# Three products side by side after a norm, attention stages one unit further apart, and value tiles inside the attention

## The chip, the core and the metric

The kernel runs on one core of one Trainium2 chip. The metric is the device time of one execution in microseconds; lower is better. All times are medians of executions, or single profiled executions where that is said. TensorE (PE) is the matmul engine, with its weight loads shown apart as PEld; VectorE is DVE, ScalarE is ACT, GpSimd is POOL, and SyncE (SP) only issues DMAs here.

## What is computed

Two transformer stacks of two layers each run one after the other on 256 tokens of width 1024; the first also carries 256 context tokens, so most of its products are 512 columns wide (in its last layer, behind the context's keys and values, only 256). Everything is float32.

```python
# first block, per layer
x  = ffn_sublayer(x, m, 0, ...); xc = ffn_sublayer(xc, mc, 0, ...)
h  = mod_norm(x, m, 1, g);       hc = mod_norm(xc, mc, 1, g)
u  = h @ w_in[l]                      # conv, pool and q, k, v channels
uc_kv = hc @ w_in[l][:, OFF_K:]       # last layer: keys and values alone
y  = concat([gated_conv, multiscale_pool, neighbourhood_attention]) @ w_out[l]
x  = x + m[:, 5, None] * y
x  = ffn_sublayer(x, m, 2, ...)       # swiglu between two products
# second block, per layer
proj = rmsnorm(x, norm_mix) @ w_in    # three attentions and 24 tiles of gates
o_a = swa_sink_attention(...); o_b = stick_breaking_attention(...); o_c = moba_attention(...)
merged = g0 * (o_a @ w_branch[0]) + g1 * (o_b @ w_branch[1]) + g2 * (o_c @ w_branch[2])
x = x + merged @ w_out
u = causal_depthwise_conv(rmsnorm(x, norm_ffn) @ w_up, conv_w, conv_b)
x = x + (silu(u_a) * u_v) @ w_down
```

## The kernel before

**Units.** Every large product is cut into units: one tile of 128 output channels, 8 (in some phases 6) tiles of 128 inputs deep, over 256 or 512 token columns. There are 612 units. A weight tile of 128x1024 is loaded by an SP DMA into one of four slots (`raw`), ACT copies it rounded into `w_hi` (line 821), and DVE subtracts to get the rest, `w_lo` (line 1086). A unit is then three matmuls for each k: hi by hi, lo by hi and hi by lo, all accumulated in PSUM, so 24 matmuls for 8 k. ACT and DVE prepare the weights of unit t+3 in the step of unit t (`split_ahead`, `AHEAD` = 3), and the slot of unit t+4 is free only when unit t is done (`acc_done`). DVE raises `lo_done` after each `w_lo`.

**Order.** Each engine has its own program, written by hand, and they meet in semaphores. Phases follow one another: a norm, `glu` (or `conv_glu` in the second block) and `residual` in turn for the three thirds of each feed-forward, `store` and `fill` for the input projections, `branch` and then `residual` on `merged`. Within a step of `conv_glu` ACT does, for each unit, the split, then a scaled copy out of PSUM (line 896), and Silu (926); DVE does the split, two tap additions that read PSUM (1178, 1182; the second raises `acc_free`, after which the bank may be written again), and for every second unit a product (1188). PE may start the first unit of the next step of four when `acc_free` says that two of the last four banks are read, and the second unit only when all four are (line 1740 and the lines below it).

**Joint start.** At the first step of a phase whose moving operand comes from a norm (`H_hi`, `H_lo`) or from a glu (`G_hi`, `G_lo`), PE runs two units side by side (lines 1701 to 1727): for each k the three matmuls of unit 0, then those of unit 1, so that the wait for the next k is paid for by two units' work. It waits first for `lo_done` of both weight tiles. A phase on `merged` has no joint start. In some feed-forward phases of the first block (`quads`) PE also computes modulation vectors in every step of four units: eight matmuls (line 1645) at the place of unit 1, which DVE copies to SBUF (1108), and four transposes (1659) at the place of unit 3.

**Attention.** While the units of `fill` run, the attention jobs are laid between them by a table of ticks, one unit to a tick (`block1_items`, `block2_items`). A job has four stages: `scores` (PE, then mask and maximum on DVE, exponentials on ACT), `weights` (DVE scales the exponentials, line 1396), `turn` (PE transposes them, 1919; ACT copies them back, 1017), `values` (PE, 1944) and `out` (DVE, 1402 and 1404). `turn_v` transposes value tiles, `rope` rotates query and key tiles. Every engine walks the same list of items, and within a tick they stand in the order of `IN_TICK`, with the fill unit (its weight split on ACT and DVE, and its copy out of PSUM on ACT) last.

Of the kernel before, what the change touches and what calls it, by code (L numbers as in the profile page):

```python
# [40 lines left out]
KD = D // P  # L41
# [16 lines left out]
Y_JOINT = 3  # L58
SLOTS = 4
# [61 lines left out]
def build_program(nc, x, c, ctx, c_ctx, w_mod, b_mod, norm_g, ffn_w_in, ffn_w_out, w_in, conv_w, pool_w,  # L121
# [318 lines left out]
    for layer in range(DEPTH):  # L440
# [33 lines left out]
    for layer in range(DEPTH):  # L474
# [3 lines left out]
                    tiles=tuple(range(SWA_TILES, N_QKV + N_GATE)), layer=layer)  # L478
# [53 lines left out]
    def block1_items(at_):  # L532
# [5 lines left out]
        parts = 2 if two else 1  # L538
        for q in range(at_["fill"].n):
            for part in range(parts):  # L540
                at(q * parts + part, "unit", (q, part, parts))
        for j in range(6):
            at(j // 3, "bias", j)
        for j in range(4):
            at(3 + 2 * j if two else j, "turn_v", j)
# [10 lines left out]
        end = at_["fill"].n * parts  # L556
        at(end - 3 if two else end - 1, "conv_in", None)
# [11 lines left out]
    def block2_items(at_):  # L569
# [7 lines left out]
        for tick, tiles in ((0, (4,)), (1, (0, 1)), (2, (2, 3)), (16, (18, 19)), (18, (22, 23)), (20, (20, 21)), (22, (24, 25))):  # L577
# [5 lines left out]
        for tick, j in ((1, 0), (11, 1), (13, 2), (23, 3), (25, 4)):  # L583
            at(tick, "turn_v", j)
        jobs = [new_job("swa", pair, 0, layer) for pair in range(4)]
        for m, j in enumerate(jobs):
            add_job(at, j, 3 + 2 * m, 1, 2, 3)
        sb = []
        for pair in range(4):
# [3 lines left out]
            at(12 + pair, "sb_scores", z)  # L593
            at(16, "sb_log", z)
            at(18 + pair, "sb_remain", z)
            at(20 + pair, "sb_values", z)
            at(20 + pair, "sb_out", z)
# [4 lines left out]
        for i, tick in enumerate((41, 43, 48)):  # L602
# [209 lines left out]
    def _(act):  # L812
# [157 lines left out]
        def act_unit(at_, q, part, parts):  # L970
# [4 lines left out]
            if part == parts - 1:  # L975
                f = ph.more["tiles"][q]
                src = bank[q % 2][:, 0:ph.width]
                act.wait_ge(acc_done, ph.start + q + 1)
                if at_["block"] == 1:
                    scale = SCALE if 8 <= f < 12 else 1.0  # L980
                    act.activation(U[:, f, 0:ph.width], src, ACT.Copy, scale=scale).then_inc(acc_free, 1)
# [1073 lines left out]
```

## Time and profile before

| | us |
|---|---|
| median of three runs | 2860.37 |
| lowest and highest of them | 2858.37 and 2863.17 |
| the profiled execution | 2863.48 |
| its span from the first to the last instruction | 2861.6 |
| PE busy in it | 2686.3 (94%) |
| DVE, ACT, POOL busy | 1456.5, 1111.2, 425.8 |
| mean granted TensorE clock | 0.972 of full |

The profiled execution took 2863.48 us, 1.9 us more than its span, and 3.1 us more than the median. PE is busy nearly all the time and the chain that ended last runs over PE for 82% of the span, so only two things can move the time: what PE has to do, and how long it stands still between matmuls. The waits of PE tell the second. DVE and ACT have spare time on average, but in the stages that are 256 columns wide a unit takes less time on PE, while the split of its weights takes the same.

### The profile page before, as it was taken

How to read it: one execution, taken by the hardware profiler on the slowest of the kernel's cores; microseconds unless marked ns; L12 is line 12 of the kernel's file. 1: busy time of each engine (PE TensorE's matmuls, PEld its weight loads, DVE VectorE, ACT ScalarE, POOL GpSimd, SP SyncE). 2: the span in 40 equal slices, each digit the busy share in tenths (PEclk: the TensorE clock that was granted, in tenths of full speed). 3: DMA queues.
4: the chain of work that ended last, by engine and by line, in shares of the span. 5: the costliest groups of instructions: out<-in, count | busy, mean ns of one | idle time of the engine just before them, and what ended most of it. 6: DMA issues, size and time to landing. Idle time of an engine off the chain costs nothing.

```text
span 2861.6 us, 43017 instructions
## 1 busy us (share of the span) xinstructions
PE 2686.3 (94%) x16586; PEld 2309.4 (81%) x16586; DVE 1456.5 (51%) x2031; ACT 1111.2 (39%) x1686; POOL 425.8 (15%) x399
## 2 busy tenths in 40 slices
PE   4999999999999999999999899889999999998998
PEld 2777877777777777777877799888889998888998
DVE  3332325465333334333355655566567776656776
ACT  2222223343222233222233444445546554554554
POOL 3100003034001012000030210210012120002111
PEclk8999999999999999999999999999999999999999
DMA  8555443215444434454323356533555654355563
GB/s 256 173 178 171 125 129 111 67 53 161 148 146 148 148 120 160 125 172 122 87 81 90 110 157 182 149 111 111 146 164 155 183 164 125 112 150 159 158 180 111
DMA packets 653894, 400.46 MB, mean 140 GB/s; under 512 B 11898, under 2 KB 614954, under 8 KB 653610
## 3 DMA queue, kind: packets, MB, share of 16 engines
q1 hardware_dynamic: 651914, 395.01, 45.6%
q0 software_dynamic: 1824, 3.29, 0.7%
q8 instruction: 108, 1.77, 0.3%
q14 instruction: 48, 0.39, 0.0%
HBM read 397.21 MB, written 1.05 MB: 139 GB/s over the span
## 4 chain that ended last, share of the span: by engine, by line
PE 82%; DVE 8%; ACT 5%; issue 2%; POOL 1%; DMA 1%; SPq 0%; DVEq 0%; ACTq 0%; POOLq 0%
PE psum L1754 17%; PE psum L1755 17%; PE psum L1756 17%; PE psum L1720 4%; PE psum L1721 4%; PE psum L1722 4%; PE psum L1838 3%; PE psum L1839 3%; PE psum L1840 3%; PE psum L1645 2%; DVE w_lo L1086 2%; ACT w_hi L821 2%; ACT probs L1004 1%; PE psum L1901 1%; PE psum L1678 1%
## 5 line engine op out<-in xcount | busy, mean ns | idle before, releaser
L1086 DVE TENSOR_TENSOR w_lo<-raw,w_hi 128x1024 fp32r<-128x1024 f32 x609 | 791.2, 1299 | 709.1 <-ACT w_hi L821 708.1
L821 ACT ACTIVATE w_hi<-raw 128x1024 fp32r<-128x1024 f32 x609 | 639.7, 1053 | 497.9 <-PE psum L1756 341.8
L1754 PE MATMUL psum<-H_hi,w_hi 128*128 128x256 f32 (+1 forms) x2112 | 714.4, 338 | 12.6 <-POOL H_lo L1545 11.6
L1755 PE MATMUL psum<-H_hi,w_lo 128*128 128x256 f32 (+1 forms) x2112 | 707.1, 335 | 0.0
L1756 PE MATMUL psum<-H_lo,w_hi 128*128 128x256 f32 (+1 forms) x2112 | 706.6, 335 | 0.0
L1754 PEld LDWEIGHTS psum<-H_hi,w_hi 128*128 128x128 f32 x2112 | 402.7, 191 | 77.4 <-issue 25.1
L1756 PEld LDWEIGHTS psum<-H_lo,w_hi 128*128 128x128 f32 x2112 | 402.8, 191 | 40.8
L1755 PEld LDWEIGHTS psum<-H_hi,w_lo 128*128 128x128 f32 x2112 | 403.1, 191 | 37.6
L1535 POOL TENSOR_TENSOR G_lo<-g,G_hi 128x512 f32 (+3 forms) x132 | 140.9, 1067 | 1433.4 <-ACT G_hi L877 1123.1
L1838 PE MATMUL psum<-H_hi,w_hi 128*128 128x256 f32 (+1 forms) x960 | 298.2, 311 | 0.0
L1839 PE MATMUL psum<-H_hi,w_lo 128*128 128x256 f32 (+1 forms) x960 | 283.4, 295 | 0.0
L1840 PE MATMUL psum<-H_lo,w_hi 128*128 128x256 f32 (+1 forms) x960 | 283.3, 295 | 0.0
L1754 PE MATMUL psum<-G_hi,w_hi 128*128 128x512 f32 (+1 forms) x792 | 266.6, 337 | 0.0
L1755 PE MATMUL psum<-G_hi,w_lo 128*128 128x512 f32 (+1 forms) x792 | 266.2, 336 | 0.0
L1756 PE MATMUL psum<-G_lo,w_hi 128*128 128x512 f32 (+1 forms) x792 | 266.1, 336 | 0.0
L1838 PEld LDWEIGHTS psum<-H_hi,w_hi 128*128 128x128 f32 x960 | 184.9, 193 | 26.8 <-issue 22.0
L1198 DVE SCALAR_TENSOR_TENSOR X<-psum,modv,X 128x256 f32<-128x256 f32 x192 | 85.4, 479 | 211.4 <-PE psum L1756 138.8
L1839 PEld LDWEIGHTS psum<-H_hi,w_lo 128*128 128x128 f32 x960 | 185.2, 193 | 6.6 <-issue 3.4
L1840 PEld LDWEIGHTS psum<-H_lo,w_hi 128*128 128x128 f32 x960 | 185.0, 193 | 4.1
L877 ACT ACTIVATE G_hi<-g 128x512 f32 (+3 forms) x88 | 50.9, 579 | 352.8 <-DVE g L1170 352.8
L1720 PE MATMUL psum<-H_hi,w_hi 128*128 128x512 f32 (+1 forms) x352 | 131.1, 372 | 42.0 <-POOL H_lo L1588 32.4
L874 ACT ACTIVATE sil<-psum 128x512 f32<-128x512 f32 (+1 forms) x88 | 47.8, 544 | 313.9 <-PE psum L1756 227.8
(188 smaller groups left out, 3716.3 us busy)
## 6 DMA issues: line engine op xcount, KB each, us to landing
raw<-ffn_w_in SPq DMA_DIRECT2D x176, 512.0 KB, 3.9
raw<-w_in SPq DMA_DIRECT2D x148, 512.0 KB, 3.7
quad_ring<-w_mod SPq DMA_DIRECT2D x66, 1024.0 KB, 6.7
raw<-w_up SPq DMA_DIRECT2D x88, 512.0 KB, 3.9
raw<-ffn_w_out SPq DMA_DIRECT2D x64, 512.0 KB, 4.0
raw<-w_out SPq DMA_DIRECT2D x32, 512.0 KB, 3.8
raw<-w_down SPq DMA_DIRECT2D x32, 512.0 KB, 3.9
raw<-ffn_w_out SPq DMA_DIRECT2D x32, 384.0 KB, 3.4
```

Of the source, the lines that this page charges most:

```text
L821: act.activation(w_hi[:, slot, :], raw[:, slot, :], ACT.Copy).then_inc(hi_done, 1)
L1086: dve.tensor_tensor(w_lo[:, slot, :], raw[:, slot, :], w_hi[:, slot, :].bitcast(F32), ALU.subtract).then_inc(lo_done, 1)
L1535: pool.tensor_tensor(lo[:, 2 * i + e, 0:width], g32[:, e, 0:width], hi[:, 2 * i + e, 0:width].bitcast(F32), ALU.subtract).then_inc(g_lo_do ...
L1720: pe.matmul(o, wh, xh[:, k, 0:width], start=k == 0, stop=False)
L1721: pe.matmul(o, wl, xh[:, k, 0:width], start=False, stop=False)
L1722: ins = pe.matmul(o, wh, xl[:, k, 0:width], start=False, stop=k == kk - 1)
L1754: pe.matmul(o, wh, xh[:, k, 0:width], start=k == 0, stop=False)
L1755: pe.matmul(o, wl, xh[:, k, 0:width], start=False, stop=False)
L1756: ins = pe.matmul(o, wh, xl[:, k, 0:width], start=False, stop=k == kk - 1)
L1838: pe.matmul(o, wh, xh[:, k, 0:ph.width], start=k == 0, stop=False)
L1839: pe.matmul(o, wl, xh[:, k, 0:ph.width], start=False, stop=False)
L1840: ins = pe.matmul(o, wh, xl[:, k, 0:ph.width], start=False, stop=k == KD - 1)
```

## The change

Four things change. First, the joint start takes three units instead of two (`JOINT` = 3), also where the moving operand is `merged`, and waits for three weight tiles. Second, in the second block's attentions the stages of a job are spread: `turn` and `values` one tick later, in the last attention (moba) `weights` too, with ropes and `turn_v` moved along; one tick more lies between the first attention and the second. Third, in the last layer of the first block the queries are stored before the attention (a new `store` phase of four units, 256 wide) and the value tiles move into the fill (four units, 512 wide, as two half units each), so that the attention there has 16 ticks instead of 12. Fourth, its jobs are placed further apart in that list. No matmul is added or removed.

```diff
+JOINT = 3
...
         if last:
-            gemm("store", 8, KD, 512, plain_source(w_in[layer], 1536), moving="h", dst="U", f0=12)
+            gemm("store", 4, KD, S, plain_source(w_in[layer], 1024), moving="h", dst="U", f0=8, scale_first=True)
+            gemm("store", 4, KD, 512, plain_source(w_in[layer], 1536), moving="h", dst="U", f0=12)
...
-        tiles = ((8, 9, 10, 11) if last else (16, 17, 18, 19)) + (6, 7, 0, 1, 4, 5, 2, 3)
-        fill = gemm("fill", 12, KD, width, tile_source(w_in[layer], tiles), moving="h", dst="U", tiles=tiles)
+        tiles = (16, 17, 18, 19, 6, 7, 0, 1, 4, 5, 2, 3)
+        fill = gemm("fill", 12, KD, width, tile_source(w_in[layer], tiles), moving="h", dst="U", tiles=tiles,
+                    widths=(512,) * 4 + (width,) * 8)
...
-                add_job(at, j, 2 + 5 * m // 4, 1, 2, 3)
+                late = m < 7
+                add_job(at, j, 2 + 12 * m // 7, 1, 2 + late, 3 + late)
...
-            add_job(at, j, 3 + 2 * m, 1, 2, 3)
+            add_job(at, j, 3 + 2 * m, 1, 3, 4)
...
-            add_job(at, j, 24 + 4 * m, 1, 2, 3)
+            add_job(at, j, 25 + 4 * m, 2, 3, 4)
...
-                    joint = first and ph.kind != "branch" and moving_wait(ph, 0) and m in ("h", "g")
+                    joint = first and ph.kind != "branch" and moving_wait(ph, 0) and m in ("h", "g", "merged")
                     if joint and u == 0:
 
-                        pe.wait_ge(lo_done, t + 2)
+                        pe.wait_ge(lo_done, t + JOINT)
                         if m == "g":
 
-                            pe.wait_ge(acc_free, ph.start - 2)
+                            pe.wait_ge(acc_free, ph.start - (2 if ph.more["seg"] is not None else 1))
...
-                            order = [(v, k) for v in range(2) for k in range(kk - 2)] + \
-                                    [(v, k) for k in range(kk - 2, kk) for v in range(2)]
+                            order = [(v, k) for v in range(JOINT) for k in range(kk - 2)] + \
+                                    [(v, k) for k in range(kk - 2, kk) for v in range(JOINT)]
                         else:
-                            at_least(pe, acc_free, ph.start)
-                            order = [(v, k) for k in range(kk) for v in range(2)]
+                            at_least(pe, acc_free, ph.start - (1 if m == "merged" else 0))
+                            order = [(v, k) for k in range(kk) for v in range(JOINT)]
...
-                    if joint and u == 1:
+                    if joint and u < JOINT:
                         continue
```

The tables of ticks move more than these lines say. Two places show what stands in a row on an engine. The first is PE at the first feed-forward phase, from the last matmul of the joint start on; `quad_ring` holds the modulation weights, `mod_rows` what DVE copied. Before:

```order
L1722 MATMUL psum<-H_lo,w_hi 128x512
L1645 MATMUL psum<-quad_ring_65,c_pad 32x512 x4
L1645 MATMUL psum<-quad_ring_66,c_pad 32x512 x4
L1754 MATMUL psum<-H_hi,w_hi 128x512
L1755 MATMUL psum<-H_hi,w_lo 128x512
L1756 MATMUL psum<-H_lo,w_hi 128x512
...
L1659 MATMUL psum<-const,mod_rows 128x128 x4
```

The same place on PE, after (line numbers are 8 higher there):

```order
L1730 MATMUL psum<-H_lo,w_hi 128x512
L1653 MATMUL psum<-quad_ring_65,c_pad 32x512 x4
L1653 MATMUL psum<-quad_ring_66,c_pad 32x512 x4
L1667 MATMUL psum<-const,mod_rows 128x128 x4
L1762 MATMUL psum<-H_hi,w_hi 128x512
L1763 MATMUL psum<-H_hi,w_lo 128x512
```

Unit 2, which stood between the eight modulation matmuls and the transposes of their result, is now part of the joint start ahead of them. The second place is DVE in the sliding-window attention of the second block, from one job's mask (line 1358) to the next one's. Before:

```order
L1358 SCALAR_TENSOR_TENSOR psum<-psum,const 128x2x384
L1361 TENSOR_REDUCE neg_max<-psum 128x2
L1369 TENSOR_TENSOR neg_max<-neg_max,sink 128x4
...
L1086 TENSOR_TENSOR w_lo<-raw,w_hi 128x1024
L1382 TENSOR_TENSOR row_sum<-row_sum,sink_e 128x4
L1385 RECIPROCAL row_inv<-row_sum 128x4
L1396 TENSOR_SCALAR probs<-probs,row_inv 128x256 x2
L1402 CAST O_hi<-psum 128x256
L1404 TENSOR_TENSOR O_lo<-psum,O_hi 128x256
```

The same stretch of DVE, after:

```order
L1366 SCALAR_TENSOR_TENSOR psum<-psum,const 128x2x384
L1369 TENSOR_REDUCE neg_max<-psum 128x2
L1377 TENSOR_TENSOR neg_max<-neg_max,sink 128x4
...
L1410 CAST O_hi<-psum 128x256
L1412 TENSOR_TENSOR O_lo<-psum,O_hi 128x256
L1094 TENSOR_TENSOR w_lo<-raw,w_hi 128x1024
L1390 TENSOR_TENSOR row_sum<-row_sum,sink_e 128x4
L1393 RECIPROCAL row_inv<-row_sum 128x4
L1404 TENSOR_SCALAR probs<-probs,row_inv 128x256 x2
L1094 TENSOR_TENSOR w_lo<-raw,w_hi 128x1024
```

The two output instructions of a job moved from behind the `weights` of the next job to ahead of the weight split in that job's `scores` tick; the rest of DVE's row between two masks is the same.

## Rows read from the trace of the kernel before

**Rows 1.** Waits of PE, whole span: total us, times, longest.

```profile
PE psum L1720 <- POOL H_lo L1588: 32.4, 12, 4.7
...
PE psum L1754 <- POOL H_lo L1545: 11.6, 4, 3.4
```

**Rows 2.** Timeline, first glu: start, duration; modulation matmuls, unit 2, transposes, DVE.

```profile
80.91 1.03 PE L1645 MATMUL psum<-quad_ring,c_pad 128*32 128x512 f32 x6
81.87 0.50 PE L1754 MATMUL psum<-H_hi,w_hi 128*128 128x512 f32 x1
...
87.46 0.27 PE L1659 MATMUL psum<-const,mod_rows 128*128 128x128 f32 x1
...
82.14 0.69 DVE L1108 COPY mod_rows<-psum 128x512 f32<-128x512 f32 x1
```

**Rows 3.** Timelines of PE and DVE where a residual starts behind a glu.

```profile
2204.13 0.28 PE L1756 MATMUL psum<-H_lo,w_hi 128*128 128x256 f32 x1
2204.25 0.28 PE L1720 MATMUL psum<-G_hi,w_hi 128*128 128x256 f32 x1
...
2204.07 1.22 DVE L1086 TENSOR_TENSOR w_lo<-raw,w_hi 128x1024 fp32r<-128x1024 f32 x1
```

**Rows 4.** Timelines of DVE, ACT and PE in the first steps of conv_glu.

```profile
2234.27 0.48 DVE L1178 SCALAR_TENSOR_TENSOR sil<-psum,vecs,sil 128x255 f32<-128x255 f32 x1 [4.41 <-ACT sil L896]
...
2239.43 0.43 DVE L1188 TENSOR_TENSOR g<-g,sil 128x256 f32<-128x256 f32 x1
...
2233.67 0.57 ACT L896 ACTIVATE sil<-psum,vecs 128x256 f32<-128x256 f32 x1 [5.07 <-PE psum L1722]
2234.14 1.05 ACT L821 ACTIVATE w_hi<-raw 128x1024 fp32r<-128x1024 f32 x1
...
2171.77 0.28 PE L1756 MATMUL psum<-H_lo,w_hi 128*128 128x256 f32 x1
2172.47 0.39 PE L1754 MATMUL psum<-H_hi,w_hi 128*128 128x256 f32 x1 [0.42 <-DVE g L1182]
```

**Rows 5.** Timelines of PE and DVE where the residual on merged starts.

```profile
2117.20 0.28 PE L1754 MATMUL psum<-H_hi,w_hi 128*128 128x256 f32 x1
...
2121.42 1.52 DVE L1086 TENSOR_TENSOR w_lo<-raw,w_hi 128x1024 fp32r<-128x1024 f32 x1 [1.80 <-ACT w_hi L821]
```

**Rows 6.** First block's last attention: chain of work and POOL's timeline behind its norm.

```profile
1487.43 1.27 POOL H_lo L1588
...
1497.01 3.71 POOL L1588 TENSOR_TENSOR H_lo<-T,H_hi 128x512 fp32r<-128x512 f32 x2
```

**Rows 7.** Waits of PE from 1534 to 1631 us, that attention and its end.

```profile
PE psum L1901 <- ACT probs L1004: 3.7, 4, 2.0
PE psum L1944 <- issue: 3.3, 2, 1.8
PE psum L1678 <- DVE w_lo L1086: 3.1, 1, 3.1
```

**Rows 8.** Waits of PE from 1871 to 2083 us, the second block's first attention stage.

```profile
PE psum L1919 <- DVE probs L1396: 8.8, 8, 1.8
PE psum L1872 <- ACT U L983: 2.3, 1, 2.3
PE psum L1864 <- DVE rope_t L1322: 0.9, 1, 0.9
```

**Rows 9.** Timeline of DVE there: two masks in a row, and an output between them.

```profile
1906.50 0.97 DVE L1358 SCALAR_TENSOR_TENSOR psum<-psum,const 128x768 f32<-128x768 f32 x1 [0.70 <-PE psum L1901]
...
1914.02 0.41 DVE L1402 CAST O_hi<-psum 128x256 fp32r<-128x256 f32 x1
...
1915.94 0.96 DVE L1358 SCALAR_TENSOR_TENSOR psum<-psum,const 128x768 f32<-128x768 f32 x1
```

**Rows 10.** Windows behind two equal waits: busy us (instructions) by engine, PEclk is the granted clock.

```profile
2399.40:2402.80 3.40, 3.40 (x17) 2.75 (x18) 2.02 (x4) 0.77 (x1) 0.00 (x0) 0.50 0.79 225
1904.80:1908.20 3.40, 3.40 (x29) 2.90 (x30) 2.67 (x4) 0.81 (x1) 0.00 (x0) 1.00 0.80 225
```

More of the change, by code:

```diff
@@ L477, in build_program @@
         fill = gemm("fill", N_QKV - SWA_TILES + N_GATE, KD, S, plain_source(w_in_2[layer], SWA_TILES * P), moving="h", dst="U2",
-                    tiles=tuple(range(SWA_TILES, N_QKV + N_GATE)), layer=layer)
+                    tiles=tuple(range(SWA_TILES, N_QKV + N_GATE)), widths=(S,) * (N_QKV - SWA_TILES + N_GATE), layer=layer)
         plan.append(("attend", dict(block=2, layer=layer, streams=1, fill=fill)))
@@ L537, in at @@
             ticks.setdefault(tick, []).append((what, arg))
-        parts = 2 if two else 1
+        tick = 0
+        last_of = {}
         for q in range(at_["fill"].n):
+            parts = at_["fill"].more["widths"][q] // S
             for part in range(parts):
-                at(q * parts + part, "unit", (q, part, parts))
+                at(tick, "unit", (q, part, parts))
+                tick += 1
+            last_of[at_["fill"].more["tiles"][q]] = tick - 1
+        end = tick
         for j in range(6):
@@ L544, in block1_items @@
         for j in range(4):
-            at(3 + 2 * j if two else j, "turn_v", j)
+            at(3 + 2 * j, "turn_v", j)
         jobs = []
@@ L554, in block1_items @@
             else:
-                add_job(at, j, 2 + 5 * m // 4, 1, 2, 3)
-        end = at_["fill"].n * parts
-        at(end - 3 if two else end - 1, "conv_in", None)
+                late = m < 7
+                add_job(at, j, 2 + 12 * m // 7, 1, 2 + late, 3 + late)
+        at(last_of[5] + 2, "conv_in", None)
         at(end, "conv_out", None)
@@ L582, in block2_items @@
         at(1, "swap", None)
-        for tick, j in ((1, 0), (11, 1), (13, 2), (23, 3), (25, 4)):
+        for tick, j in ((4, 0), (11, 1), (14, 2), (25, 3), (28, 4)):
             at(tick, "turn_v", j)
@@ L600, in block2_items @@
             j["first"] = m == 0
-            add_job(at, j, 24 + 4 * m, 1, 2, 3)
-        for i, tick in enumerate((41, 43, 48)):
+            add_job(at, j, 25 + 4 * m, 2, 3, 4)
+        for i, tick in enumerate((42, 44, 48)):
             at(tick, "sigmoid", i)
@@ L976, in act_unit @@
                 f = ph.more["tiles"][q]
-                src = bank[q % 2][:, 0:ph.width]
+                width = ph.more["widths"][q]
+                src = bank[q % 2][:, 0:width]
                 act.wait_ge(acc_done, ph.start + q + 1)
                 if at_["block"] == 1:
-                    scale = SCALE if 8 <= f < 12 else 1.0
-                    act.activation(U[:, f, 0:ph.width], src, ACT.Copy, scale=scale).then_inc(acc_free, 1)
+                    act.activation(U[:, f, 0:width], src, ACT.Copy).then_inc(acc_free, 1)
                 elif f < N_QKV:
@@ L1830, in pe_unit @@
             t = ph.start + q
+            width = ph.more["widths"][q]
             xh, xl = (H_hi, H_lo) if at_["block"] == 1 else (H2_hi, H2_lo)
@@ L1836, in pe_unit @@
                 wh, wl = (w[:, t % SLOTS, k * P:k * P + P] for w in (w_hi, w_lo))
-                o = bank[q % 2][:, 0:ph.width]
-                pe.matmul(o, wh, xh[:, k, 0:ph.width], start=k == 0, stop=False)
-                pe.matmul(o, wl, xh[:, k, 0:ph.width], start=False, stop=False)
-                ins = pe.matmul(o, wh, xl[:, k, 0:ph.width], start=False, stop=k == KD - 1)
+                o = bank[q % 2][:, 0:width]
+                pe.matmul(o, wh, xh[:, k, 0:width], start=k == 0, stop=False)
+                pe.matmul(o, wl, xh[:, k, 0:width], start=False, stop=False)
+                ins = pe.matmul(o, wh, xl[:, k, 0:width], start=False, stop=k == KD - 1)
             if part == parts - 1:
```

12 lines of the change are left out of this document (6 added, 6 removed).

## The prediction

> **What bounds the kernel now.** I read the waits of PE first, then the timeline at each place where PE stands still. PE is busy 94% of the span and the change neither adds nor removes a matmul, so the time can move only by how long PE waits and by which of its two clock levels it has. Two groups of waits are what the change aims at. Where a phase follows a norm, PE waits 32.4 us in all for `H_lo` (12 times), and 11.6 us at the product on `merged` [rows 1]. The reader should see in the timelines that each of those 12 is one wait for the first k, after which the joint start hardly stops: more units side by side can't shorten it. In the attentions PE waits mostly for `weights` [rows 8].
>
> The scale of everything is the unit. Matmuls 256 wide follow one another every 0.12 us [rows 3], so a unit of 24 takes 2.9 us; 512 wide, 5.6 us [rows 2]. The split of one unit's weights takes 1.05 us on ACT and then 1.22 on DVE [rows 3, 4]. In a 256-wide stage that leaves little.
>
> **The joint start of three: what it takes.** Four terms, all losses.
>
> (a) *Modulation vectors.* PE's eight modulation matmuls end at 81.9, DVE copies their result from 82.14 to 82.83, and the transposes of it came at 87.46, because unit 2 lay between [rows 2]. The order now puts them directly behind. PE could go on at 81.87 and goes on at 82.89: 1.0 us. Nine phases have these vectors: 9 x 1.0 = +9.2. The bounds are 0.7 (the copy alone) and 1.5 (where DVE has residual sums ahead of it).
>
> (b) *The third weight tile.* A residual behind a glu starts at 2204.25; the third tile's `w_lo` ends at 2204.07 + 1.22 = 2205.29 [rows 3]. Its split can't come sooner, since its slot is freed by the unit before last. PE waits 1.1 us: six times in the second block. In the first block's 256-wide layer the chain is shorter by the taps; between 0 and 1.1, I take 0.8, three times. 6 x 1.1 + 3 x 0.8 = +9. A 512-wide unit hides it. Waits for `G_lo` in the short third disappear, 2 x 0.7: -1.4.
>
> (c) *The readers' backlog.* Three units now end almost together, and only one 2.9 us unit follows before PE wants banks back; the second unit of the next step wants all four banks read. Work it for `conv_glu`, from T, when PE leaves the joint start. Unit 0 ended at T-0.5. ACT copies it (0.57), DVE does two taps (2 x 0.48, with gaps 1.0), then `w_lo`, the taps of unit 1 (they end at T+3.2), `w_lo`, taps, a product of 0.43, `w_lo`, taps of unit 3 [rows 4]. From the copy's end that is 4 x 1.0 + 3 x 1.22 + 0.43 = 8.1 us, less 0.1 at each hand-over inside DVE: T+7.7. PE wanted unit 5 at T+5.8: +2.0. That PE really stands at this wait shows in the trace, once, behind a norm: 0.70 instead of 0.12 between two matmuls, released by a late tap [rows 4]. There a Silu table load lies in the chain as well, and I count 2.5. Four thirds at 2.0, two at 2.5: +13. For the first block's 256-wide layer the chain has no taps: splits of 1.22, a product of 0.43 and ACT's copies give +1.0, three times: +3. If ACT and DVE overlapped wholly this term would be 0, and it can't exceed twice.
>
> (d) *Merged.* PE now waits until the third `w_lo` ends, 2121.42 + 1.52 = 2122.94, where it used to start at 2117.20 [rows 5]. Then 72 matmuls run without a stop, half of them slow. That ends where the three units ended before, within 1 us: 0.
>
> What it gives: two norms behind which a later `H_lo` was waited for, -1.6.
>
> **The last layer of the first block.** The new 256-wide store uses `H_lo` faster than it comes. The last two take 3.71 us together, against 1.27 for one that runs alone [rows 6], and are done 1.8 us after PE could use them. The phase boundary then costs the backlog of (c) again, four copies and three splits, +2.5. In the attention itself 3.7 + 3.3 + 3.1 = 10.1 us of waits [rows 7] plus 0.16 for each restart of PE (0.58 lost in rows 4 for a wait of 0.42) could go. Two stay: the second `scores` behind the first's exponentials, 0.9, and the `w_lo` at the end, which stands behind `conv_in` on DVE as before, 3.5. Gain 5.9, loss 4.2: -1.7.
>
> On the slow `H_lo`: the rows show it while DVE's `w_lo` subtraction runs. The Trainium skill (SBUF — State Buffer, "Who interferes with whom") says that a DVE instruction with two SBUF inputs and a GpSimd one that reads SBUF can't run at once, the later one stands; the trace agrees. By that rule alone, with the split moved out of the way, this part would be about 1.1 us better; the change does not move it.
>
> **The second block's attentions.** Per layer, waits of 8.8 + 2.3 + 0.9 = 12.0 us [rows 8], 10 restarts of 0.16, and one stretch at half clock behind them. Such a stretch holds 17 matmuls where 29 fit [rows 10]; 12 x 0.12 = 1.4. Together 15.0 us. All would go if only the distance counted. But in the sliding-window part DVE and ACT run in a ring: two masks are 9.44 us apart [rows 9], and PE's own work for that is 8.5 (two units, 5.8, and as an estimate 2.7 for the job's matmuls). Out of this ring the change takes the outputs, 2 x 0.41; 8.6 stays, and ACT's copies of the turned weights come behind exponentials, so that `values` waits instead, about 2.5 us over four jobs. In the stick-breaking part the unit two further on needs the copy that the rope waited for, and the next suffix sum needs DVE: of the 3.9 lost there (2.3, a restart of 0.16, and 1.4 for the slow matmuls behind) some 1.5 goes, and 2.4 stays. In moba `weights` is done just as `turn` comes (0.1). So about 5 come back: -10 per layer, -20.2 in all. Bounds per layer: -15, and -6, if the ring's lateness holds through moba.
>
> **Sum.** 9.2 + 9 - 1.4 + 13 + 3 + 0 - 1.6 - 1.7 - 20.2 = +9.3 us. The profiled execution of 2863.48 becomes 2872.8; it stood 3.1 above the median, so the median goes from 2860.4 to 2869.7.
>
> **Rivals.** *The distance wins.* No ring in the attentions, -30 instead of -20, and -4 more in the first block: 2856. For it: DVE is busy only half the time. Against: the 9.44 us between masks. *The readers keep up.* If ACT and DVE drain three banks while unit 3 runs, (c) is 0, and if the third tile is there, (b) too; this decides at DVE's taps of unit 3 ending before T+5.8 instead of T+7.7. Then +9.3 - 16 - 7.6 = -14: 2846, faster. Against: the trace has PE already waiting there with two units. *The clock falls at the new waits.* Of two equal waits of 1.76 us one was followed by 3.4 us at 1.2 GHz and one was not [rows 10]. At the six backlog waits this would cost 6 x 1.4: 2878. The Trainium skill (TensorE: Matmul & The Clock Gate, "A second HAM failure mode: psum-queue depth-cycling") says that short idles between groups can be enough to make the clock swing; the one row agrees and the other doesn't.
>
> **Numbers.** Forecast 0.54, by itself 2863 to 2876; distance wins 0.22; readers keep up 0.13; clock 0.11. A measurement of this kernel tells 0.2%, 5.7 us, from no change. Slower than 2866.1: 0.46 of the forecast and all of the clock case, 0.57. Faster than 2854.7: the readers' case and a third of the distance case, 0.20. Within: 0.23. The range reaches down past the distance case and up past the clock's, 2853 to 2880.
>
> **What would show it.** In the profile after: transposes of line 1667 waiting for `mod_rows` about 1 us nine times; residuals behind conv_glu waiting 1.1 us for `w_lo`; waits of some 2 us for taps in the first steps of conv_glu; no waits for line 1404's weights but new ones at `values` for the turned weights. The sum of the attention terms is the one I trust least: waits there of under 2 us per layer would prove me wrong, and so would conv_glu without its wait.

## The result, and the profile after

| | before | after |
|---|---|---|
| median, seven runs each | 2861.55 us | 2868.74 us |
| lowest to highest | 2858.37 to 2863.85 | 2866.70 to 2871.59 |
| the profiled execution | 2863.48 | 2866.70 |
| its span | 2861.6 | 2864.9 |
| PE busy in it | 2686.3 | 2679.2 |

The changed kernel is slower: the ratio to before is 1.0027, with a 95% interval of 1.0016 to 1.0038, so 7.2 us by the medians. 9.3 us were forecast. The two profiled executions lie closer together (3.3 us in the span) than the medians, because the one of before lies 1.9 above its median and the one of after is the lowest of its seven. What is read from the pair as a total would be wrong by 4 us. What is read from one wait is not, and what is read from a phase only where the phase holds a stretch at half clock (1.2 instead of 2.4 GHz) in one of the two.

First the waits of PE in the whole span of the changed kernel, as total us, number of times and longest (all line numbers are 8 higher than before):

```profile
PE psum L1728 <- POOL H_lo L1596: 32.7, 12, 4.7
PE psum L1728 <- DVE w_lo L1094: 21.1, 12, 5.7
...
PE psum L1667 <- DVE mod_rows L1116: 12.2, 13, 2.4
...
PE psum L1762 <- DVE g L1190: 8.6, 6, 1.4
...
PE psum L1953 <- ACT probs_t L1025: 5.9, 7, 1.6
...
PE psum L1762 <- DVE sil L1190: 3.2, 6, 1.2
```

The 32.4 us for `H_lo` of [rows 1] are still there, 32.7. The 11.6 us on `merged` became part of the wait for `w_lo`: 5.6 and 5.7 of the 21.1. The 16.8 us at `weights`, of which [rows 8] shows one layer's part, are gone, and 5.9 at `values` came. New are nine waits for a third weight tile and one of 2.2 at the new store, nine at the modulation vectors of 0.81 or 0.82 each (12.2 against 4.9 us before), and those for the taps of `conv_glu`.

Next the answer to [rows 2], the same place in the first glu. PE's timeline (start, duration, engine and line), and DVE's copy:

```profile
84.47 0.39 PE L1730 MATMUL psum<-H_lo,w_hi 128*128 128x512 f32 x1
84.78 1.92 PE L1653 MATMUL psum<-quad_ring,c_pad 128*32 128x512 f32 x16
87.52 0.66 PE L1667 MATMUL psum<-const,mod_rows 128*128 128x128 f32 x4 [0.82 <-DVE mod_rows L1116]
```

```profile
85.11 1.23 DVE L1094 TENSOR_TENSOR w_lo<-raw,w_hi 128x1024 fp32r<-128x1024 f32 x1 [8.49 <-ACT w_hi L829]
86.78 0.69 DVE L1116 COPY mod_rows<-psum 128x512 f32<-128x512 f32 x1 [0.44 <-PE psum L1653]
```

The transposes stand directly behind the modulation matmuls and wait 0.82 us for the copy of 0.69. The residual that answers to [rows 3], and merged, which answers to [rows 5]:

```profile
2203.56 0.38 PE L1728 MATMUL psum<-G_hi,w_hi 128*128 128x256 f32 x1 [0.94 <-DVE w_lo L1094]
...
2118.85 0.58 PE L1728 MATMUL psum<-H_hi,w_hi 128*128 128x256 f32 x1 [5.63 <-DVE w_lo L1094]
```

And the answer to [rows 4], the readers' backlog of conv_glu, on ACT (the first copy out of PSUM), on DVE (one row of each kind, then the last tap) and on PE:

```profile
2235.61 0.56 ACT L904 ACTIVATE sil<-psum,vecs 128x256 f32<-128x256 f32 x1 [7.60 <-PE psum L1730]
```

```profile
2236.21 0.48 DVE L1186 SCALAR_TENSOR_TENSOR sil<-psum,vecs,sil 128x255 f32<-128x255 f32 x1 [6.94 <-ACT sil L904]
2236.72 0.48 DVE L1190 SCALAR_TENSOR_TENSOR sil<-psum,vecs,sil 128x254 f32<-128x254 f32 x1
2237.16 1.23 DVE L1094 TENSOR_TENSOR w_lo<-raw,w_hi 128x1024 fp32r<-128x1024 f32 x1
...
2243.36 0.48 DVE L1190 SCALAR_TENSOR_TENSOR g<-psum,vecs,g 128x254 f32<-128x254 f32 x1
```

```profile
2239.35 0.39 PE L1762 MATMUL psum<-H_hi,w_hi 128*128 128x256 f32 x1 [0.18 <-DVE sil L1190]
...
2243.90 0.39 PE L1762 MATMUL psum<-H_hi,w_hi 128*128 128x256 f32 x1 [1.42 <-DVE g L1190]
```

PE left the joint start at 2236.1 (T). The last tap ends at 2243.84, which is T + 7.7, and PE's sixth unit (unit 5 when the first is 0) starts then, after a wait of 1.42.

**Lengths of phases.** Where two kernels differ only in waits, the best view is the time from a phase's first product to that of the next, read from PE's timeline. This table holds the phases that moved. A wait at the start of a phase counts in the one ahead of it.

| phase | before | after | three_alone | pairs |
|---|---|---|---|---|
| glu with modulation vectors, typical (835.3 us before) | 97.53 | 98.33 | 98.32 | 97.53 |
| last layer, first block: store, fill and output product | 161.1 | 156.2 | 159.3 | 160.4 |
| 256-wide glu, second third | 46.14 | 47.97 | 47.96 | 46.15 |
| fill, second block's layers | 198.4, 199.0 | 186.9, 186.9 | 196.9, 196.9 | 186.9, 186.9 |
| branch and merged, both layers | 72.5, 72.8 | 72.1, 72.8 | 72.1, 72.7 | 73.8, 72.3 |
| conv_glu, first third (behind a norm) | 49.2, 49.3 | 53.0, 52.0 | 53.1, 52.2 | 49.4, 49.0 |
| conv_glu, second and third thirds | 46.14, 34.62 | 49.36, 37.82 | 49.36, 37.82 | 46.14, 34.62 |

The last two columns are experiments, which follow.

### The profile page after: what moved, and what is told of

Its sections match the earlier page's. It is cut to its first block, busy times and chain, and to the rows that moved or that the text cites. A ratio compares the mean times of both kernels' runs of the same rounds, so it can differ in the third digit from the quotient of the medians.

```text
span 2864.9 us, 42972 instructions
## 1 busy us (share of the span) xinstructions
PE 2679.2 (94%) x16586; PEld 2304.1 (80%) x16586; DVE 1452.4 (51%) x2031; ACT 1108.2 (39%) x1686; POOL 419.4 (15%) x399
## 3 DMA queue, kind: packets, MB, share of 16 engines
HBM read 397.21 MB, written 1.05 MB: 139 GB/s over the span
## 4 chain that ended last, share of the span: by engine, by line
PE 83%; DVE 9%; ACT 4%; issue 2%; POOL 1%; DMA 1%; SPq 0%; DVEq 0%; ACTq 0%; POOLq 0%
PE psum L1762 14%; PE psum L1764 14%; PE psum L1763 14%; PE psum L1728 6%; PE psum L1729 6%; PE psum L1730 6%; PE psum L1847 3%; PE psum L1849 3%; PE psum L1848 3%; DVE w_lo L1094 3%; PE psum L1653 2%; ACT w_hi L829 1%; PE psum L1910 1%; PE psum L1953 1%; PE psum L1686 1%
## 5 line engine op out<-in xcount | busy, mean ns | idle before, releaser
L1762 PE MATMUL psum<-H_hi,w_hi 128*128 128x256 f32 (+1 forms) x1864 | 629.4, 338 | 13.7 <-DVE g L1190 8.6
L1763 PE MATMUL psum<-H_hi,w_lo 128*128 128x256 f32 (+1 forms) x1864 | 622.4, 334 | 0.0
L1764 PE MATMUL psum<-H_lo,w_hi 128*128 128x256 f32 (+1 forms) x1864 | 622.1, 334 | 0.0
L1762 PEld LDWEIGHTS psum<-H_hi,w_hi 128*128 128x128 f32 x1864 | 353.9, 190 | 68.7 <-issue 18.4
L1764 PEld LDWEIGHTS psum<-H_lo,w_hi 128*128 128x128 f32 x1864 | 354.0, 190 | 35.9
L1763 PEld LDWEIGHTS psum<-H_hi,w_lo 128*128 128x128 f32 x1864 | 354.1, 190 | 33.2
L1847 PE MATMUL psum<-H_hi,w_hi 128*128 128x256 f32 (+1 forms) x960 | 300.3, 313 | 2.4 <-ACT U L991 2.4
L1849 PE MATMUL psum<-H_lo,w_hi 128*128 128x256 f32 (+1 forms) x960 | 285.2, 297 | 0.0
L1848 PE MATMUL psum<-H_hi,w_lo 128*128 128x256 f32 (+1 forms) x960 | 285.1, 297 | 0.0
L1728 PE MATMUL psum<-H_hi,w_hi 128*128 128x256 f32 (+1 forms) x600 | 211.9, 353 | 56.1 <-POOL H_lo L1596 32.7
L1762 PE MATMUL psum<-G_hi,w_hi 128*128 128x512 f32 (+1 forms) x660 | 222.1, 337 | 0.0
L1763 PE MATMUL psum<-G_hi,w_lo 128*128 128x512 f32 (+1 forms) x660 | 221.8, 336 | 0.0
L1764 PE MATMUL psum<-G_lo,w_hi 128*128 128x512 f32 (+1 forms) x660 | 221.8, 336 | 0.0
L1729 PE MATMUL psum<-H_hi,w_lo 128*128 128x256 f32 (+1 forms) x600 | 207.9, 347 | 0.0
L1730 PE MATMUL psum<-H_lo,w_hi 128*128 128x256 f32 (+1 forms) x600 | 207.3, 345 | 0.0
L1847 PEld LDWEIGHTS psum<-H_hi,w_hi 128*128 128x128 f32 x960 | 183.0, 191 | 27.5 <-issue 22.0
L1848 PEld LDWEIGHTS psum<-H_hi,w_lo 128*128 128x128 f32 x960 | 183.4, 191 | 8.1 <-issue 3.8
L1728 PEld LDWEIGHTS psum<-H_hi,w_hi 128*128 128x128 f32 x600 | 123.9, 206 | 81.0 <-issue 54.0
```

Of the source, the lines that this page charges most:

```text
L1728: pe.matmul(o, wh, xh[:, k, 0:width], start=k == 0, stop=False)
L1729: pe.matmul(o, wl, xh[:, k, 0:width], start=False, stop=False)
L1730: ins = pe.matmul(o, wh, xl[:, k, 0:width], start=False, stop=k == kk - 1)
L1762: pe.matmul(o, wh, xh[:, k, 0:width], start=k == 0, stop=False)
L1763: pe.matmul(o, wl, xh[:, k, 0:width], start=False, stop=False)
L1764: ins = pe.matmul(o, wh, xl[:, k, 0:width], start=False, stop=k == kk - 1)
```

## The experiments

The two parts of the change were run alone first, then each term of the sum, then what the terms suggest. Differences are of medians against the kernel before unless said otherwise, with the ratio and its interval.

**The attention part alone: pairs.**

```diff
-JOINT = 3
+JOINTS = dict(h=2, g=2, merged=0)
```

> The changed kernel with the joint start back at two units (and none on merged): only the attention tables, the query store and the value tiles in the fill are left of the change. By the prediction's terms these give -20.2 - 1.7 = -21.9 against before: 2839.6. By the lengths of phases in the two profiles (fills of the second block -11.5 and -12.1, the first block's last store, fill and output product -4.9) -28.5: 2833. A rival, that the cores of the gain are the joint start's (behind a longer joint start the queues of DVE and ACT are shifted, and the attentions profit from that), gives less than -10: above 2851.

Measured: 2840.30 us, ratio 0.9924 (0.9910 to 0.9937), -20.1. The fills of the second block have the lengths of the changed kernel to 0.1 us. So the gain belongs to the attention tables and needs nothing of the joint start. The forecast of -21.9 lies 1.8 away, well within the interval of some 4 either way. The -28.5 that the two profiles seemed to say was wrong, for two reasons that come below.

**The joint start alone: three_alone.** Kernel before, with the hunks on the joint start of the diff above.

```diff
+JOINT = 3
...
-                        pe.wait_ge(lo_done, t + 2)
+                        pe.wait_ge(lo_done, t + JOINT)
```

> The kernel before with the joint start of three, on merged too, and nothing else. By the prediction's terms +9.2 + 9 - 1.4 + 13 + 3 + 0 - 1.6 = +31.2 against before: 2892.7. By the lengths of phases in the two profiles +35: 2896. If the terms are independent, this run's difference and that of pairs add up to the changed kernel's +7.2 within 3 us. The rival, that the two parts meet in the same queues, has a sum that is off by more than 5.

Measured: 2891.55 us, ratio 1.0107 (1.0091 to 1.0122), +31.2. The two parts add up to +11.1 and the changed kernel has +7.2. The 3.9 between lie outside the 3 that were named beforehand for independent parts and inside the 5 for parts that meet, and the intervals (3 to 4.5 us either way on each) cover them, so the medians do not decide. The spans of the profiled executions give +28.0 and -23.2 against +3.3, which leaves 1.5. The phases decide for the places where they can be compared: the fills are alike in the changed kernel and in pairs, and the `conv_glu` behind a glu in the changed kernel and in three_alone, to 0.1 us.

This run also bears on what a stretch at half clock in the fill belongs to. In the profiled execution of the kernel before there are three such stretches of 3.4 us in the second block's attentions; by the prediction's working each costs 1.4 us. Windows of before and of three_alone, the latter at the same places in the program (busy us and instructions of PE, PEld, DVE, ACT and POOL, then the granted clock):

```profile
1965.90:1969.30 3.40, 3.40 (x17) 3.31 (x16) 2.52 (x3) 1.78 (x3) 1.82 (x1) 0.50 0.66 191
```

```profile
2420.80:2424.20 3.40, 3.40 (x30) 3.07 (x31) 2.44 (x6) 1.09 (x3) 0.00 (x0) 1.00 0.81 234
1982.60:1986.00 3.40, 3.40 (x30) 3.13 (x30) 2.14 (x4) 2.16 (x3) 0.00 (x0) 1.00 0.54 158
```

With the same attention tables and the same waits in the fills three_alone kept 2.4 GHz throughout, and its fills are 196.9 us long instead of 198.4 and 199.0, 3.6 less for three stretches. So the new tables are not needed for the stretches to be absent. That they come and go between executions of one kernel is inferred: each kernel has one profiled execution, and three_alone also differs by its joint start. For it speaks that the granted clock of the kernel before, in executions of the same program, ran from 0.970 to 0.974, with 2865.1 us at the one end and 2856.5 at the other. Against three_alone the tables bring 10.0 us a layer, in both layers: -20.0, the whole of pairs' -20.1.

**Three units behind a norm, two behind a glu: h3_g2.**

```diff
-JOINT = 3
+JOINTS = dict(h=3, g=2, merged=3)
```

> The changed kernel with three units only where the moving operand is from a norm or is merged; behind a glu (the residual phases) two, as before. If the third weight tile is what these starts pay, the nine waits for w_lo (0.65 to 0.94 us each, with the restart 9.0 in all) go, and the later squares before two norms (+1.1, +1.4, perhaps a third) too: -9 - 3 - 0.8 (one start with modulation vectors) + 0.8 (G_lo waits back) = -12 against the changed kernel: 2857. If the price is not the third tile but the weight tiles' order in general (the wait is only shown first there and comes back at the next unit), it stays within 4 us of the changed kernel.

Measured: 2857.67 us, ratio 0.9988 (0.9979 to 0.9997), 11.1 below the changed kernel, 12 expected. All nine waits for the third weight tile are gone, one of the nine waits at the modulation vectors with them, and PE's waits for the squares ahead of the norms fell from 20.3 to 18.1 us. What was expected holds: the third tile is paid once at the start and not again. (The waits for the squares are PE's, at the start of a norm, for POOL's sum of squares.)

**Two units behind a norm, three behind a glu: h2_g3.**

```diff
-JOINT = 3
+JOINTS = dict(h=2, g=3, merged=0)
```

> The changed kernel with two units where the moving operand is from a norm, none on merged, three behind a glu. If the readers' backlog in the first steps of conv_glu and of the 256-wide glu is the price (12 + 2.4 by the changed kernel's profile) and the modulation vectors' copy another 8 x 0.8: -14.4 - 6.4 + 1.6 (later H_lo waits back) = -19 against the changed kernel: 2850. The waits for taps (1.4 us in the second unit of the second step) should be gone from the trace, save the 0.4 of the kernel before. If the backlog were set by DVE's load in the phase as a whole and not by the three units that end together, it would show elsewhere in the same phase and the gain would be under 9.

Measured: 2852.99 us, ratio 0.9968 (0.9957 to 0.9979), 15.8 below the changed kernel, 19 expected. Of the shortfall 2.4 us show at one place, the new 256-wide store of the first block, which took 20.7 us instead of 18.3 and has a stretch at half clock in this execution. The waits of PE from 2196 to 2320 us (two conv_glu phases and a residual) show what went, first the changed kernel, then this one:

```profile
PE psum L1762 <- DVE g L1190: 2.8, 2, 1.4
PE psum L1728 <- DVE w_lo L1094: 1.9, 2, 0.9
PE psum L1728 <- issue: 1.1, 2, 0.6
PE psum L1762 <- DVE sil L1190: 0.4, 2, 0.2
```

```profile
PE psum L1729 <- DVE w_lo L1094: 1.9, 2, 0.9
PE psum L1729 <- issue: 1.1, 2, 0.6
```

The backlog is the three units' and not the phase's: with two it is 0 in these phases. The lengths give its price: of the +3.20 of a conv_glu 1.1 is the third tile of the residual behind it, and 2.1 the backlog.

**Is the backlog DVE's chain? narrow_tap.** On the changed kernel, with the second tap addition on 14 columns, which leaves out most of the convolution's third tap.

```diff
-                        dve.scalar_tensor_tensor(dst[:, 2:S], bank[b][:, 0:S - 2],
+                        dve.scalar_tensor_tensor(dst[:, 2:16], bank[b][:, 0:14],
...
-                                                 dst[:, 2:S],
+                                                 dst[:, 2:16],
```

> The changed kernel with the second tap addition of conv_glu on 14 columns instead of 254 (this leaves out most of the convolution's third tap; the work left out is about 0.3 of the 0.48 us of each such DVE instruction). If the readers' backlog is DVE's chain of taps, splits and products, four taps shorter by 0.3 lie between PE and its fifth unit: each of the six phases gives back 4 x 0.3 = 1.2 of its 1.9 us (the one behind a norm of its 3.0), 6 x 1.2 = 7.2: 2861.5, and the wait of 1.4 us at the second unit of the second step shrinks to about 0.2. If ACT's copies (0.57 each behind splits of 1.05) set it, the waits stay at 1.4 and the time within 2 of the changed kernel.

Measured: 2864.08 us, ratio 1.0010 (1.0001 to 1.0019), 4.7 below the changed kernel. 7.2 were expected if DVE's chain were all. The tap in its short form and the split behind it in DVE's timeline, and PE's waits for taps from 2200 to 2320 us:

```profile
2237.35 0.23 DVE L1190 SCALAR_TENSOR_TENSOR sil<-psum,vecs,sil 128x14 f32<-128x14 f32 x1
2237.78 1.23 DVE L1094 TENSOR_TENSOR w_lo<-raw,w_hi 128x1024 fp32r<-128x1024 f32 x1 [0.20 <-ACT w_hi L829]
```

```profile
PE psum L1762 <- DVE g L1190: 2.0, 2, 1.1
```

Each tap took 0.25 us less, not 0.3, so 1.0 lay in the chain. From the first copy to the last tap it became only 0.57 shorter (8.23 to 7.66 us), because DVE now waits 0.20 for ACT's `w_hi`, and ACT stands at DVE's results in turn. The wait at the first unit of the second step (0.18) is gone, that at the second fell from 1.4 to 1.1. So DVE's chain sets the backlog, but ACT is just behind it: of the 1.0 us taken out of the chain the backlog gives back about half. The phases became 0.8 to 1.0 shorter, five of the six, since the residual behind each waits 0.25 less for its third weight tile too. The rival with ACT in the lead, with waits left at 1.4, falls by these waits; the total alone (4.7, intervals of 3 either way) would not tell.

**The modulation matmuls ahead of the joint start: early_three.** On the changed kernel.

```diff
-                    if ph.quads and u == 1:
+                    if ph.quads and u == (0 if first and m in ("h", "g") else 1):
                         pe_ring_quad(ph.quad0 + i)
...
+                    early = first and ph.more.get("moving", "h") in ("h", "g")
+                    if ph.quads and early and u == 0:
+                        quad_to_rows(ph.quad0 + i)
                     split_ahead(ph, u, i)
```

> The changed kernel with the eight modulation matmuls of a phase's first step ahead of the joint start instead of behind it, and DVE's copy of their result moved ahead of its first weight split of the phase (nothing else, nothing left out). The transposes stay behind the joint start, where the copy has then long been done. If what the nine phases lose (0.77 to 0.81 us each in the profile) is PE standing at that copy, all nine give it back: -7. Besides, behind three norms the eight matmuls now stand in PE's wait for H_lo (3.8 us). They take 0.43 us each at full clock and about twice that at half clock, so they end later than H_lo, and the gain there is only that PE is busy earlier: 0 to 3.8 each, I take 2: -6. Together 2856. Rival: the copy's place on DVE, ahead of a weight split, delays the third or fourth weight tile by as much as was gained: 2866 or more.

Measured: 2848.08 us, ratio 0.9954 (0.9941 to 0.9968), 20.7 below the changed kernel, where 13 were expected. All nine waits for the copy are gone (4.9 us in 4 waits are left, as before the change). The rest came in larger than I thought at two places. PE's timeline behind a norm:

```profile
681.64 3.64 PE L1656 MATMUL psum<-quad_ring,c_pad 128*32 128x512 f32 x16
685.51 0.47 PE L1731 MATMUL psum<-H_hi,w_hi 128*128 128x512 f32 x1 [0.23 <-POOL H_lo L1599]
```

At half clock the modulation matmuls take 3.64 us against 1.92 above, and fill the 3.8 us that PE had waited for `H_lo` nearly to the end. With the shorter stretch at half clock behind them such a glu is 4.3 and 5.2 us shorter, 0.8 of it the copy. (My expectation named 0.43 us for each of eight matmuls. By the 1.92 for all of them it is 0.24; the trace has two rows for each.) And behind residuals the matmuls fell into a wait of 1.02 us that I had not read: PE's joint start stood there until all four banks had been read, though it writes only three. Five glus behind a residual give 2.05 each, with the 0.77 counted that the moved matmuls add at the end of the phase ahead: 0.78 is the copy, 1.27 this wait with its restart.

**The same on pairs: early_pairs.**

> The kernel of pairs (joint start of two, the attention and last-layer parts of the change) with the same earlier place of the modulation matmuls. Here no wait for their copy exists to be saved, so only the three norms can give: 0 to -11, I take -6: 2834. If the half clock behind the norms eats it, 2840, as pairs.

Measured: 2826.30 us, ratio 0.9883 (0.9867 to 0.9898), 14.0 below pairs, where 6 were expected. The expectation had only the norms; the five glus behind a residual give 1.27 each here too, 6.4 in all. It is tempting to set the difference to early_three's 20.7, which is 6.7, beside nine copies at 0.78, which are 7.0. That would be luck: by the profiled spans the difference is 2.6, four intervals of some 4 us lie on it, and the two 512-wide glus behind a norm are also 2.5 us shorter with three units than with two once the modulation matmuls stand ahead (95.4 against 97.9). The phases give the second way to (a). The five glus behind a residual are 0.8 us longer in the changed kernel than in pairs (98.3 against 97.5 in the longer ones), and alike to 0.01 us in early_three and early_pairs (95.49 in the longer ones), where the copy is out of the way.

**The sliding-window part near again: swa_near.** On pairs.

```diff
-            add_job(at, j, 3 + 2 * m, 1, 3, 4)
+            add_job(at, j, 3 + 2 * m, 1, 2, 3)
```

> The kernel of pairs with turn and values of the four sliding-window jobs back at two and three ticks from the scores, as in the kernel before; the other tables as changed. By the prediction the spread saves half of the 4.75 us that PE loses at turn in a layer there (new waits at values take the other half, and did so in the profile: 2.6): back come 2 x 2.1 = +4.3, 2844.6. By the rival of the prediction (only the distance counts and the ring of DVE does not) the near table would cost 2 x 4.8 = +9.5.

Measured: 2847.53 us, ratio 0.9949 (0.9935 to 0.9962), +7.2 against pairs. Its runs scatter widely (2839.7 to 2848.9), so the lengths are the better measure: both fills are 3.0 us longer, +6.0. Expected were 4.3, by the rival 9.5. The waits of PE in this part, near and then far:

```profile
PE psum L1929 <- DVE probs L1404: 3.9, 4, 1.5
```

```profile
PE psum L1954 <- ACT probs_t L1025: 2.1, 3, 1.5
```

The ring is there: the far table does not remove the wait but turns 4.5 us of loss (with restarts) into 2.6. The rest of the 3.0, 1.1 us, is no wait. With the far table `turn` stands ahead of a fill unit and `values` ahead of the next `scores`, with the near one it is the other way round, and the changes between kinds of matmuls are 0.17 us cheaper for each job (see the last section), 0.7 in four. Without the waits and their restarts PE's steps in a fill add up to 182.0 us here and 181.0 in pairs.

**The moba part near again: moba_near.** On pairs.

```diff
-            add_job(at, j, 25 + 4 * m, 2, 3, 4)
+            add_job(at, j, 25 + 4 * m, 1, 2, 3)
```

> The kernel of pairs with the four jobs of the last attention (moba) back at one, two and three ticks from the scores, as in the kernel before; the other tables as changed. PE's waits for weights there in the profile before (with restarts 1.0 + 1.4 + 1.4 + 1.4 = 5.3 us a layer) come back in full, twice 5.3: +10.6, 2851. The changed table left no wait there, so the distance is all that counts in this part. Rival: with the jobs one tick later in the phase the ring of DVE is loaded differently and only half comes back: 2845.

Measured: 2852.10 us, ratio 0.9965 (0.9951 to 0.9978), +11.8 against pairs. The waits are back as they were, and the fills 5.9 and 6.0 us longer:

```profile
PE psum L1929 <- DVE probs L1404: 4.6, 4, 1.3
```

Expected were 10.6 in all, 5.3 of waits and restarts a layer. Here distance is all that counts among the waits, as the rival *the distance wins* said; the 0.6 above the 5.3 a layer is again no wait. Of the 10.0 us a layer 3.0 are thus the sliding window, 5.95 moba, and 1.05 is left for the ropes and the stick-breaking part, where new waits (1.2 and 1.0) took the place of 2.3 and 0.9.

**The first block's last layer as before: last_near.** On pairs.

```diff
-            gemm("store", 4, KD, S, plain_source(w_in[layer], 1024), moving="h", dst="U", f0=8, scale_first=True)
-            gemm("store", 4, KD, 512, plain_source(w_in[layer], 1536), moving="h", dst="U", f0=12)
+            gemm("store", 8, KD, 512, plain_source(w_in[layer], 1536), moving="h", dst="U", f0=12)
...
-                add_job(at, j, 2 + 12 * m // 7, 1, 2 + late, 3 + late)
+                add_job(at, j, 2 + 5 * m // 4, 1, 2, 3)
```

> The kernel of pairs with the last layer of the first block as in the kernel before (queries, keys and values in one store of eight 512-wide or 256-wide units as they were, value tiles ahead of the attention, 12 ticks). By the prediction the change gave 1.7 there with loss 4.2 and gain 5.9: +1.7, 2842. By the profile of pairs the three phases are 0.7 shorter than before: +0.7, 2841. By the profile of the changed kernel they are 4.9 shorter, 2.9 of it where a half-clock stretch of the kernel before is missing: if that belongs to the change and not to one execution, 2845.

Measured: 2839.30 us, ratio 0.9926 (0.9912 to 0.9939), 1.0 below pairs. The two intervals cover each other, so this part of the change is worth nothing that can be measured, where -1.7 was forecast. An effect of 1.7 lies inside the intervals as well, so its size is not refuted. The three phases are 1.05 us shorter here than in pairs, and how much of them runs at half clock differs from one profiled execution to the next: 161.1 us before, 159.3 in three_alone with the same plan. Of the 4.9 us that the profiles of before and after put down to the change 2.9 are in the output product, which took 34.6 us in the changed kernel and 38.0 in pairs with the same program there and a stretch at half clock in it. The pieces that cost show in the changed kernel, at the store of the queries and at the boundary behind it:

```profile
1505.50 0.39 PE L1728 MATMUL psum<-H_hi,w_hi 128*128 128x256 f32 x1 [0.88 <-POOL H_lo L1596]
1511.90 0.47 PE L1728 MATMUL psum<-H_hi,w_hi 128*128 128x512 f32 x1 [2.20 <-DVE w_lo L1094]
```

**A version that takes what gave and leaves what cost: best.** On early_pairs. Three units start together only in stores and in 512-wide glus, two in the other joint starts, and the joint start waits only for the banks that it writes.

```diff
-                    joined = JOINTS.get(m, 0)
+                    joined = 3 if m == "h" and (ph.kind == "store" or width == 512) else JOINTS.get(m, 0)
...
-                            at_least(pe, acc_free, ph.start - (4 - joined if m == "merged" else 0))
+                            at_least(pe, acc_free, ph.start - (4 - joined))
```

> The kernel of early_pairs with two things taken from the runs so far, nothing left out. The joint start is three units where it lost nothing, in the 512-wide phases behind a norm or a residual and in the store phases (0.6 to 0.9 us each in five of them, 2.5 each in two first-block glus behind a norm when the modulation matmuls stand ahead), and two in the 256-wide glus and the residuals. And it asks only for the banks that it writes to be read (one of the last four for three units still unread, two for two) instead of all four: PE stood 1.0 us at that in the 512-wide and 0.56 to 0.62 in the 256-wide glu starts behind a residual, six of these: -3.9 with restarts. Sum -3.3 - 5 - 3.9 = -12: 2814. Rival: the banks asked for later are waited for at the next unit instead, so that only the other two terms are left: 2818.

Measured: 2814.58 us, ratio 0.9836 (0.9822 to 0.9849): 46.5 us faster than before and 54 faster than the changed kernel. The bank wait at glu starts is gone (1.2 once in the 512-wide phases, 0.7 to 0.8 six times in the others), and the two 512-wide glus behind a norm are 2.5 shorter each. PE's largest wait:

```profile
PE psum L1732 <- POOL H_lo L1599: 21.1, 12, 3.8
```

It was 32.4 in [rows 1]. Joint starts did not shorten it (32.7 in the changed kernel), matmuls that do not need `H_lo` did.

## Why the prediction was right, point by point

| step | forecast | measured | from |
|---|---|---|---|
| (a) modulation vectors | +9.2 | +7.0 | nine waits of 0.81 or 0.82, 0.78 in the lengths behind residuals |
| (b) third weight tile | +9 | +9.0 | six of 0.94 and three of 0.65, 0.16 for each restart |
| waits for `G_lo` | -1.4 | -0.9 | waits, two of them |
| (c) backlog, conv_glu | +13 | +11.8 | phase lengths in h3_g2 |
| (c) backlog, 256-wide glu | +3 | +3.1 | the same |
| (d) merged | 0 | -0.4, 0 | phase lengths |
| norms | -1.6 | about -2 | store phases, three_alone |
| sum of the joint start | +31.2 | +31.2, 26 to 35 | three_alone |
| first block's last layer | -1.7 | 0, within 2 | last_near against pairs |
| second block's attentions | -20.2 | -20.0 | fills, against three_alone |
| whole change | +9.3 | +7.2 | medians |

The forecast was +9.3, and +7.2 came. The backlog was the term on which the sign hung. It was worked out as a chain of DVE rows up to T + 7.7, and the trace has it at T + 7.7. Without it the change would have been a gain of some 8 us (7.2 less 14.9), on the side of the rival that put the readers in time. The mechanism was right; that the total came within 2.1 us is in part luck, since the two halves have intervals of 4 either way and their measured sum is +11.1.

Where it was off:

- **(a)** counted 1.0 us from the start of the first row behind the modulation matmuls to the copy's end. Between these matmuls and a unit some 0.2 pass in any case, and 0.78 was lost. The lower bound given was 0.7. In the three phases behind a norm the lengths moved by +0.7, -0.5 and +0.4, so there the 0.78 rests on the wait alone.
- **A term was missing.** The backlog of a residual phase runs on into the norm: POOL's sum of squares, for which PE waits there, was late by 1.1 and 1.4 us more than before, together 2.4 of waits in the whole span (17.9 to 20.3). I had followed the backlog only to the next unit. It stood against (a) being too large. That the sum came out at 31.2 to the digit is luck: the measured terms with this one add up to 30.0, the profiled spans give 28.0, and the interval is 9 us wide.
- **The attentions' sum was right with wrong parts.** It took out 1.4 us a layer for a stretch at half clock, where three_alone's fills show none with the old tables. It left out 1.5 a layer for the changes between kinds of matmuls: without the waits and their restarts PE's steps in the last fill add up to 182.5 us in three_alone and 181.0 in pairs. The waits that were to come back at `values` and in the stick-breaking part were forecast at 5.0 and are 5.1 (2.1 + 1.2 + 1.0 and five restarts), above the 2 us that would have proved the working wrong.
- **The last layer** gave nothing instead of 1.7. The losses were seen where they were forecast (a last `H_lo`, a boundary of 2.35 with its restart for the 2.5). So the gain of 5.9 was too high, if anything. (By its own parts, 10.1 and seven restarts less 0.9 and 3.5, the working gives 6.8.) Which of its four waits gave less isn't settled, since the half-clock stretches around them differ from one profiled execution to the next by as much.

The rivals: *the distance wins* holds for moba alone. *The readers keep up* fell with the waits above. *The clock falls at the new waits* fell too. A window over the backlog of a conv_glu in the changed kernel has the granted clock at full (the third figure from the end):

```profile
2236.00:2246.00 10.00, 8.40 (x68) 8.00 (x67) 9.43 (x16) 8.30 (x14) 1.78 (x2) 1.00 0.52 145
```

All six backlogs were at 2.4 GHz, in this run and in three_alone and h3_g2. In the same row DVE is busy for 9.43 of 10 us and ACT for 8.30: this is a place where they bound the kernel, with shares of 51% and 39% over the span.

## What to carry to other kernels

By these runs, starting more units side by side pays only where PE waits for a *later* piece of the shared operand; a wait for the first piece stays as long, and the readers of PSUM then get all units at once. Before widening such a start, walk the chain of the reading engines from the moment that PE leaves it to the moment PE wants a bank back: if it is longer than the one unit that lies between, the difference is the price, in every phase. Fill a wait for the first piece with work that needs nothing of it, let a start wait only for the banks it writes, and compare phase lengths over several kernels before a difference at half clock is put down to an edit.

## What the runs showed of the hardware

- **The half clock is not fixed by the order of the program around it.** The same tables with the same waits had three stretches at 1.2 GHz inside the attentions of one profiled execution (17 matmuls in 3.4 us) and none in that of another kernel (30). Three of them made two fills 3.6 us longer, and an output product of 35 to 38 us differed by 3.4 between two kernels that have the same program there. The mean granted clock of one kernel's executions ran from 0.970 to 0.974. A wait of 1.4 us in conv_glu was followed by full clock in all eighteen cases seen.
- **Changes between kinds of matmuls cost without a wait.** From the last `values` matmul (a weight tile of 128x64) to the first of a fill unit the starts lie 0.20 us apart in swa_near. From the last transpose (128x128) to such a unit they lie 0.03 apart in pairs, four changes of each, and none of them has idle time for a released wait in its row. The order of the pieces within a tick is thus worth up to 0.17 us for each change. No run changes the order alone.
- **A tap of 14 columns takes 0.23 us, of 254 columns 0.48.** By these two, some 0.2 us of each, nearly half of the wide one, do not go with its columns.
